# Padding folded into the bias on GpSimd, and a new order of projections, in a two-layer encoder kernel on eight cores

### Which function is being tuned?

```python
for l in range(DEPTH):                      # 2 layers, D_MODEL 1024, float32
    h = rmsnorm(x, norm_g[l])
    proj = jnp.einsum('bsd,de->bse', h, w_in[l])
    qa, ka, va, za, qb, kb, vb, zb, ga, gb = jnp.split(proj, split_idx, axis=-1)
    # A: 8 heads of 64, chunks of 64 rows, 8 chunks to the left, bias by clipped distance
    ya = chunked_relbias_attention(qa, ka, va, rel_bias[l])
    ya = jnp.einsum('bse,ed->bsd', ya * jax.nn.silu(za), w_a_out[l])
    # B: 8 query heads, 2 key heads, 1 chunk to the left, a sink in each softmax
    yb = sliding_window_sink_gqa(rope(qb), rope(kb), vb, sinks[l])
    yb = jnp.einsum('bse,ed->bsd', yb * jax.nn.silu(zb), w_b_out[l])
    merged = jax.nn.sigmoid(ga) * ya + jax.nn.sigmoid(gb) * yb
    x = x + jnp.einsum('bsd,de->bse', merged, w_out[l])
return rmsnorm(x, final_g)
# in chunked_relbias_attention, for each chunk of queries:
#   scores = q k^T * d**-0.5 + bias;  scores = where(valid, scores, -inf);  softmax;  p v
```

### What does the change do?

- The padding leaves TensorE. `qk` makes no matmul of ones with `pad_bc`; GpSimd adds the padding to the bias for each A unit (`with_pad`, into two buffers `bm`), one step ahead, and `maxes` reads that sum. The bias has two buffers in place of three, and layer 0 has three score buffers in place of four.
- The projections of layer 0 have a new order: those of pairs 1 run over steps 0 to 8; of the last pair two of three parts of the keys and one of two of the queries run in steps 18 to 21, the values in 22 to 25, and the rest in 26 and 27; branch B's last queries begin in step 38, and the z projections run in steps 44 to 62.
- In blocks 6 to 13 of layer 0 (the later A blocks and branch B's keys and values) ScalarE makes the high part and GpSimd the low part, mostly one step later; the steps of the splits move.
- In layer 0 the rotary scratch has two buffers, and a B unit waits for the part of the queries that it reads, not for the last part.
- In layer 1 all transposes of staged projections stand behind the first piece of the step. Before the gates a wait on the last low probabilities moves behind the gates, and one on the last projection behind the first gate.

```diff
...
 TAB_STEPS = 17
-MASK_STEPS = 13
+MASK_STEPS = 12
 PI2 = (6.25, 135 / 2 ** 12, 237 / 2 ** 20)
...
-def q_pieces(p):
-    return [add_piece(0, "Q", p, i, [("qA", p)], [None]) for i in range(2)]
+def q_pieces(p, parts=(0, 1)):
+    return [add_piece(0, "Q", p, i, [("qA", p)], [None]) for i in parts]
...
 spread(0, q_pieces(0), -1, -1)
-spread(0, k_pieces(0, 1) + q_pieces(1), 0, 7, KC - 1)
+spread(0, k_pieces(0, 1) + q_pieces(1), 0, 8, KC - 1)
 spread(0, k_pieces(0, 2) + v_pieces(0, 1, [0, 1, 2, 3]) + q_pieces(2), 9, 17)
-spread(0, k_pieces(0, 3) + v_pieces(0, 1, [4, 5, 6, 7]) + q_pieces(3), 20, 27)
+K3 = [add_piece(0, "K", 3, i, [("kA", 3)], [None]) for i in range(2)] + q_pieces(3, [0])
+spread(0, K3, 18, 21)
+spread(0, v_pieces(0, 1, [4, 5, 6, 7]), 22, 25)
+spread(0, [add_piece(0, "K", 3, 2, [("kA", 3)], [None])] + q_pieces(3, [1]), 26, 27)
 QB0 = kv_pieces(0) + qb_pieces(0, 0)
...
 spread(0, QB0[-1:], 37, 37)
-spread(0, qb_pieces(0, 1), 40, 44)
-spread(0, z_pieces(), 45, 61)
+spread(0, qb_pieces(0, 1), 38, 43)
+spread(0, z_pieces(), 44, 62)
 V_FIRST[1] = v_pieces(1, None, HT[1])
...
+EARLY = 6
...
 SPLIT_AT = [{}, {}]
-for n, s in ((6, 1), (7, 3), (8, 7), (9, 9), (10, 15), (11, 20), (12, 26), (13, 27), (14, 29), (15, 31), (16, 37), (17, 38),
+for n, s in ((6, 3), (8, 6), (9, 10), (7, 13), (10, 15), (11, 19), (12, 26), (13, 26), (14, 30), (15, 32), (16, 35), (17, 36),
              (18, 41), (19, 42), (20, 46), (21, 47), (22, 49), (23, 50), (24, 52), (25, 53), (26, 56), (27, 58), (28, 60)):
...
 LATE0 = 29
+IN_A = range(EARLY, 14)
+LOW_AT = [{}, SPLIT_AT[1]]
+for s, some in SPLIT_AT[0].items():
+    for n in some:
+        LOW_AT[0].setdefault(s + (n in IN_A[:6] or n == IN_A[7]), []).append(n)
 LATE1 = W[1, "ab", 0]
...
     SPLIT_AT[1].setdefault(max(FIRST_USE[n] - 2, -2), []).append(n)
-EARLY = 6
...
 LOAD_AT[1][12] += range(OUT1, OUT1 + 4)
-BIAS_BUFS = 3
+BIAS_BUFS = 2
 BRANCH_ORDER = ((0, 0), (1, 0), (0, 1), (1, 1), (2, 0), (2, 1), (3, 0), (3, 1))
...
         ptb = [at(f"ptb{i}", [P, 2, 2, 2, P], F32R, 102 + 5 * i) for i in range(2)]
-        s_buf = [[at(f"s0{i}", [P, SW], F32, 146 + 2.5 * i) for i in range(4)],
+        s_buf = [[at(f"s0{i}", [P, SW], F32, 146 + 2.5 * i) for i in range(3)],
                  [at(f"s1{i}", [P, SW], F32, 176 + 2.5 * i) for i in range(3)]]
+        bm = [[at(f"bm{l}{i}", [P, SW], F32, kb) for i, kb in enumerate(at_)] for l, at_ in enumerate(((193, 153.5), (193, 92)))]
         bias = [at(f"bias{i}", [P, SW], F32, 188 + 2.5 * i) for i in range(BIAS_BUFS)]
-        rc = [at("rc0", [P, 512], F32, 80), at("rc1", [P, 256], F32, 100)]
-        rs = [at("rs0", [P, 512], F32, 82), at("rs1", [P, 256], F32, 186.5)]
+        rc = [[at(f"rc0{i}", [P, 512], F32, 80 + 4 * i) for i in range(2)], [at("rc1", [P, 256], F32, 100)]]
+        rs = [[at(f"rs0{i}", [P, 512], F32, 82 + 4 * i) for i in range(2)], [at("rs1", [P, 256], F32, 186.5)]]
         ya = at("ya", [P, HP, NB], F32, 178)
...
         corner = at("corner", [P, 2, CHUNK], F32, 195.5)
-        pad_bc = at("pad_bc", [P, SEQ], F32R, 196)
         pad_f = at("pad_f", [P, SEQ], F32, 196)
...
         def hi_engine(n):
-            return "act" if n <= 1 or n in OUT0_LATE or (n >= BEFORE1 and n % 2) else "pool"
+            return "act" if n <= 1 or n in IN_A or n in OUT0_LATE or (n >= BEFORE1 and n % 2) else "pool"
...
-        SPLIT_ORDER = [n for n in range(BEFORE1) if not whole(n)] + [n for s in sorted(SPLIT_AT[1]) for n in SPLIT_AT[1][s]]
+        SPLIT_ORDER = [*range(EARLY), *(n for s in sorted(SPLIT_AT[0]) for n in SPLIT_AT[0][s]),
+                       *(n for n in range(LATE0, BEFORE1) if not whole(n))] + [n for s in sorted(SPLIT_AT[1]) for n in SPLIT_AT[1][s]]
         NTH = {n: i for i, n in enumerate(SPLIT_ORDER)}
...
+        def rotated(n):
+
+            l = PIECES[n].l
+            return [v[l][(ROPE_NO[n] if l == 0 else 0) % len(v[l])] for v in (rc, rs)]
+
         def rows_of(u):
...
         A_UNITS = [t for t in UNITS if t.which == "A"]
+
+        def bm_no(t):
+
+            return A_UNITS.index(t) + 1
+
+        def bm_of(t):
+            return bm[t.l][t.i % 2]
...
                         former = last_of_head(h - BIAS_BUFS)
-                        if former.i == s:
-                            sp.wait_ge(mx_done, former.g + 1)
+                        if former.i == s + 1:
+                            sp.wait_ge(bm_done, bm_no(former))
                             load_bias(h)
...
                 pool.wait_ge(pad_in, 16)
-                step(pool.tensor_scalar(pad_bc[:, :], pad_f[:, :], 1.0, 1.0, ALU.mult, ALU.mult))
                 for i, m in enumerate(QT[0]):
-                    step(pool.tensor_scalar(mask_b[0:CHUNK, i, CHUNK:P], pad_bc[0:CHUNK, m * P - CHUNK:m * P].bitcast(F32),
+                    step(pool.tensor_scalar(mask_b[0:CHUNK, i, CHUNK:P], pad_f[0:CHUNK, m * P - CHUNK:m * P],
                                             1.0, 1.0, ALU.mult, ALU.mult))
...
                 pool.tensor_tensor(ends, ends, corner[:, :, :], ALU.add).then_inc(bias_set, 1)
+
+            def with_pad(t):
+
+                w, k0 = len(t.keys) * P, t.keys[0] * P
+                pool.wait_ge(bias_set, head(t) + 1)
+                wait(pool, mx_done, t.g - 1)
+                pool.tensor_tensor(bm_of(t)[:, 0:w], bias[head(t) % BIAS_BUFS][:, SW - w:SW], pad_f[:, k0:k0 + w],
+                                   ALU.add).then_inc(bm_done, 1)
...
                 for s in range(STEP0[l], STEPS[l]):
-                    for t in units[FIRST_B[l]:]:
-                        if t.i == s + 1:
-                            sinks_of(t)
+                    if 0 <= s + 1 < FIRST_B[l]:
+                        with_pad(units[s + 1])
                     if l == 1:
...
                         probs(units[s])
+                    if FIRST_B[l] <= s + 1 < len(units):
+                        sinks_of(units[s + 1])
                     for h in range(l * HEADS + BIAS_BUFS, (l + 1) * HEADS):
-                        if first_of_head(h).i == s + (2, 1)[l]:
+                        if first_of_head(h).i == s + 2:
                             corners(h)
...
                         for n in SPLIT_AT[l].get(s, ()):
-                            split(n)
+                            split_hi(n)
+                        for n in LOW_AT[l].get(s, ()):
+                            split_lo(n)
...
                         mm = pe.transpose(turned(n)[:, cb, j * P:j * P + P],
-                                          rc[x.l][:, j * wide + cb * P:j * wide + cb * P + P], ident[:, :])
+                                          rotated(n)[0][:, j * wide + cb * P:j * wide + cb * P + P], ident[:, :])
                 mm.then_inc(rt_ps, 1)
...
                         q, k = q1_st[:, 2 * t.p + t.u], k_st[1][t.p][t.u]
-                    own, k0 = (len(t.keys) - 1) * P, (t.keys[0] - KT[t.l][0]) * P
-                    for a, b in ((0, 384), (384, own + P)):
+                    w, k0 = len(t.keys) * P, (t.keys[0] - KT[t.l][0]) * P
+                    for a, b in ((0, 384), (384, w)):
                         dst = scores_psum(t)[:, a:b]
                         pe.matmul(dst, q[:, 0, :], k[:, k0 + a:k0 + b], start=True, stop=False)
-                        if a < own:
-                            end = min(b, own)
-                            pe.matmul(scores_psum(t)[:, a:end], ones[:, :], pad_bc[:, t.keys[0] * P + a:t.keys[0] * P + end],
-                                      start=False, stop=False)
                         mm = pe.matmul(dst, q[:, 1, :], k[:, k0 + a:k0 + b], start=False, stop=True)
...
                     return
-                if t.m == QT[t.l][0] and t.p % 2 == 0:
-                    half = t.p // 2
-                    last = PN[t.l, "QB", half, 2 if t.l == 0 else 0]
-                    pe.wait_ge(pj_out, max(OUT_NO[last], OUT_NO[PN[t.l, "KV", 0, 6]]))
+                if t.p % 2 == 0 and (t.l == 1 or t.m % 2):
+                    of = PN[t.l, "QB", t.p // 2, (t.m - NA) // 2 if t.l == 0 else 0]
+                    pe.wait_ge(pj_out, max(OUT_NO[of], OUT_NO[PN[t.l, "KV", 0, 6]]))
                 wait(pe, mx_done, t.g if t.i == FIRST_B[t.l] else t.g - 1)
...
                         qk(units[s])
-                    if l == 1:
-                        for n in staged_at(l, s - 1):
-                            if n not in ROPE_NO:
-                                turn(n)
-                    for n, first, end in FILL[l].get(s, ()):
-                        piece(n, first, end)
-                    if l == 1:
-                        for n in staged_at(l, s - 1):
-                            if n in ROPE_NO:
-                                turn(n)
+                    for i, (n, first, end) in enumerate(FILL[l].get(s, [(None, 0, 0)])):
+                        if n is not None:
+                            piece(n, first, end)
+                        if i == 0 and l == 1:
+                            for m in staged_at(l, s - 1):
```

(26 more changed lines are left out.)

### Where does the old version spend its time?

One profiled execution on the slowest core, in us unless ns is written; L12 is line 12 of the kernel. 1 busy time (PEld: TensorE's weight loads), 2 busy tenths in 40 slices (PEclk: granted clock), 3 DMA queues, 4 the chain that ended last, 5 costly groups with the idle time before them and its releaser, 6 DMA issues.

```text
span 789.7 us, 12781 instructions; the slowest of 8 cores (782.8 to 789.7 us)
## 1 busy us (share of the span) xinstructions
PE 760.2 (96%) x5004; PEld 724.1 (92%) x5004; DVE 390.7 (49%) x983; ACT 290.4 (37%) x696; POOL 294.7 (37%) x278
## 2 busy tenths in 40 slices
PE   8899999899999799998999999999999999989996
PEld 7899999899999799998999999999888889978985
DVE  4864675645577787777511111112146245463432
ACT  4624664544555455555311011111312234443302
POOL 1404551331541555768455442381660032111100
PEclk9999999999999999999999999999999999999998
DMA  8334215111201131112122220323723063745760
GB/s 257 93 85 163 90 44 146 58 30 38 76 6 50 54 108 35 58 52 72 54 60 74 81 81 27 117 72 94 252 107 84 21 212 114 246 158 207 267 240 27
DMA packets 25117, 81.15 MB, mean 103 GB/s; under 512 B 3777, under 2 KB 3777, under 8 KB 25058
## 3 DMA queue, kind: packets, MB, share of 16 engines
q1 hardware_dynamic: 25058, 80.34, 31.4%
HBM read 79.76 MB, written 5.82 MB: 108 GB/s over the span
## 4 chain that ended last, share of the span: by engine, by line
PE 85%; DVE 7%; ACT 2%; POOL 2%; issue 2%; DMA 1%; DVEq 0%; ACTq 0%; POOLq 0%
PE acc L823 20%; PE acc L825 20%; PE acc L824 20%; PE acc L868 5%; PE acc L955 3%; PE acc L940 3%; PE acc L1100 2%; PE acc L1089 2%; PE acc L915 2%; PE acc L910 2%; DMA w_raw<-weights 1%; PE acc L928 1%; PE acc L961 1%; PE acc L944 1%; POOL w_lo L728 1%
## 5 line engine op out<-in xcount | busy, mean ns | idle before, releaser
L823 PE MATMUL acc<-hTb,w_hi 128*128 128x320 f32 x576 | 179.6, 312 | 1.9 <-POOL w_lo L728 1.2
L825 PE MATMUL acc<-hTb,w_lo 128*128 128x320 f32 x576 | 179.4, 312 | 0.0
L824 PE MATMUL acc<-hTb,w_hi 128*128 128x320 f32 x576 | 179.3, 311 | 0.0
L728 POOL TENSOR_TENSOR w_lo<-w_raw,w_hi 128x1024 fp32r<-128x1024 f32 x59 | 142.0, 2407 | 4.9
L722 POOL TENSOR_SCALAR w_hi<-w_raw 128x1024 fp32r<-128x1024 f32 x59 | 67.8, 1149 | 138.2 <-DMA w_raw<-weights 134.8
L823 PEld LDWEIGHTS acc<-hTb,w_hi 128*128 128x128 f32 x576 | 109.5, 190 | 2.5 <-POOL w_lo L728 1.4
L824 PEld LDWEIGHTS acc<-hTb,w_hi 128*128 128x128 f32 x576 | 109.4, 190 | 0.0
L825 PEld LDWEIGHTS acc<-hTb,w_lo 128*128 128x128 f32 x576 | 109.3, 190 | 0.0
L777 POOL TENSOR_SCALAR s<-s,small 128x640 f32<-128x640 f32 (+1 forms) x48 | 37.6, 782 | 164.3 <-DVE small L1531 164.3
L823 PE MATMUL acc<-w_hi,hTb 128*128 128x256 f32 (+1 forms) x256 | 77.5, 303 | 1.2 <-DVE hTb L1414 0.6
L825 PE MATMUL acc<-w_hi,hTb 128*128 128x256 f32 (+1 forms) x256 | 76.7, 300 | 0.0
(11 more groups left out here) (215 smaller groups left out, 1618.2 us busy)
## 6 DMA issues: line engine op xcount, KB each, us to landing
w_raw<-weights SPq DMA_DIRECT2D x96, 512.0 KB, 4.6
wy_raw<-weights SPq DMA_DIRECT2D x12, 512.0 KB, 5.2
bias<-bias_dram SPq DMA_DIRECT2D x16, 320.0 KB, 4.8
xt<-x SPq DMA_DIRECT2D x8, 512.0 KB, 11.5
bias_dram<-ext_dram SPq DMA_DIRECT2D x1, 2560.0 KB
xr<-x SPq DMA_DIRECT2D x5, 512.0 KB, 9.5
wo_raw<-weights SPq DMA_DIRECT2D x4, 512.0 KB, 9.9
wx_raw<-weights SPq DMA_DIRECT2D x4, 512.0 KB, 9.0
```

The lines of the kernel that those rows point to most:

```text
L728: pool.tensor_tensor(lo, raw, hi.bitcast(F32), ALU.subtract).then_inc(lo_pool, 1)
L823: pe.matmul(dst, stat[0], mov[0], start=first, stop=False)
L824: pe.matmul(dst, stat[0], mov[1], start=False, stop=False)
L825: return pe.matmul(dst, stat[1], mov[0], start=False, stop=last)
```

### How long did it take before?

| | before |
|---|---|
| median of 3 runs | 788.67 us (787.66 to 789.01) |
| the profiled execution | 791.5 us, span 789.7 us on the slowest core |
| PE busy | 760.2 us (96%), 5004 matmuls |
| DVE / ACT / POOL busy | 390.7 (49%) / 290.4 (37%) / 294.7 us (37%) |
| chain that ended last | PE 85%, DVE 7%, ACT 2%, POOL 2%, issue 2%, DMA 1% |

### Faster or slower?

New time over old: 1.0173, so slower.

The changed kernel took 826.38 us in the median of its four timed runs (802.07 to 858.77), against 788.84 us (787.66 to 789.02). The ratio is 1.0173, with a 95% interval of 1.0148 to 1.0197, so the kernel is 1.7% slower. The profiled run took 802.07 us. It was forecast at 776 us.

The account below looks back on a forecast made before the run. TensorE was taken to bound the kernel in layer 0's attention. From 788.7 us, less 9.2 for padding matmuls and 5 for gaps, plus 1.5 of new waits, came 776 us, range 770 to 782.

Parts of the forecast that it names:

- The padding matmuls are worth 9.2 us, nearly all on the path: Layer 0's attention: taking 48 wide and 40 narrow padding matmuls off TensorE saves 9.2 us, nearly all setting the end.
- the forecast's prices: Layer 0's padding matmuls on TensorE: about 150 ns for each of 384 columns, about 50 ns for each of 128.
- the narrow ones: The 40 padding matmuls of 128 columns on TensorE, priced at about 50 ns each.
- The new order gains 5 us in the gaps: TensorE's idle time and lower clock in the stretches from 145, 205 and 250 us: 5 of 8 us won back.
- The gap at 145 us: Stretch from 145 us, two steps without projections: TensorE idle for 2.1 us, the 0.92 clock costing another 1.2 us.
- New waits of 1.5 us for the two late low parts: Last pair's query block behind step 20's scaling, branch B's last low part ending step 27: 1.5 us for both.
- The additions on GpSimd stay off the path: 48 padding additions of about 1.5 us each, one step ahead on a mostly idle GpSimd, should not delay the end.
- The strongest way to the other side: GpSimd's queue delays maxima; half of layer 0's 40 steps lose 0.8 us: about 792 us; chance of slower 0.04.

Follow-up runs that it names:

- the second measurement of the changed kernel: The changed kernel run once more with no edit, beside the kernel before: median 800.07 us (798.14 to 809.4), ratio 1.0136 (1.0113 to 1.0159).
- run 6: Not a run number: the words "in another run 6 and 7" mean cores 6 and 7, in the changed kernel measured again without edit, median 800.07 us.

### Why was the prediction wrong?

Forecast were 776 us and a faster kernel; it is 1.7% slower (ratio 1.0173, 1.0148 to 1.0197). **The main cause of the measured slowdown is a hold of TensorE's clock at 0.81 of full speed on a pair of cores: 158.9 us long in the profiled run, it makes them end at 800 us while the other six end near 786 us.** It came in five runs of five of the changed kernel, and in none of 26 of the kernel before. And without it the change would have gained nothing either: undisturbed cores (mean clock of 0.975 or more) took 786.1 us against 785.2 us. Each weight block is split into a high and a low part, and new waits for the low parts of three blocks ate most of the gain. Of the 26 us between the forecast and the 802 us of the first measurement, the hold is about one half and the gain that did not come the other. With those three parts made by VectorE at the ends of steps 19 and 26, in place of GpSimd at the ends of steps 20, 26 and 27, the same kernel took 781.59 us, ratio 0.9907 (0.9888 to 0.9925), with undisturbed cores at 777.8 us.

Point by point:

- **The padding matmuls are worth 9.2 us, nearly all on the path: about right as work, wrong on the path.** With the padding alone moved to GpSimd, undisturbed cores stood at 785.3 us against 785.2 us; with the new order in both kernels, taking the matmuls out brought 4.4 us (790.5 to 786.1). As work they were priced about rightly: with the new order step 28 begins at 200.2 us without them and at 204.9 us with them, 4.7 us, where the forecast's prices make 5.3 for the 28 units before it. (Records 120 ns shorter would price the narrow ones at 30 ns and not 50, and all at 8.4 us.) But in the steps in which TensorE waited for a low part or a short chain afterwards, less work in front made the wait longer, and the additions themselves held up a low part and, with the padding alone moved, two maxima (1.6 us of TensorE's waits).
- **The new order gains 5 us in the gaps: wrong in sign.** With the order alone (the padding still added by TensorE), undisturbed cores took 790.5 us, 5.3 us more than before. The gap at 145 us did shrink in the changed kernel (2.1 to 0.5 us idle), and a larger wait opened in step 20: 4.1 us with the order alone. A second one, for which the forecast had nothing, stands at the beginning of layer 1: 2.5 to 2.8 us, until VectorE has made the low part of the first queries, on every core of the kernels with the new order and in neither with the old one.
- **New waits of 1.5 us for the two late low parts: the right waits, sized five times too small.** They were 4.2 us in step 20 and 3.8 us before step 29. Moving the first to VectorE alone brought undisturbed cores to 782.6 us, moving the two of the second alone to 782.4 us, and both 777.8 us: 8.3 us in all. Behind each of them the granted clock fell to half (1.2 GHz) on all eight cores, and in step 20 matmuls then stood 0.27 us apart in place of 0.15; with the three parts moved both falls were gone. The kernel before has such falls too, the one at 155 to 158 us on all its cores, so they are not all a new cost. The sum also should have followed the queue: behind step 20's scores come the maximum, the exponential, the scaling (0.8 us) and then the low part (2.3 us), while the projection that needs it is due after two thirds of the step's projections.
- **The additions on GpSimd stay off the path: their length was right (1.54 us against 1.5), the conclusion wrong.** One stands between the two low parts of branch B's blocks: the longest wait outside step 20 was 1.7 us with the order alone, and the one before step 29 was 3.8 us with the additions. The Trainium skill, page "GPSIMD Engine Reference", section 3.1, puts `tensor_tensor` with its two inputs at about 2.6 cycles for an element, as a floor of the read port; at the 1.2 GHz of the same section that is, as an estimate, 2.2 us for 1024 elements and 1.4 us for 640. The trace agrees roughly: the low part over 1024 elements took 2441 ns and the addition over up to 640 took 1539 ns.
- **Not in the forecast: the clock.** Nothing in it allowed for a clock between half and full. What the runs show of its cause is which parts it comes with: with the order alone, 0 runs of 4 were held; with the padding alone, 0 of 9; with both, 5 of 5; with both but not the wait in step 20, 1 of 7; with both but not the wait before step 29, 2 of 10; with both and neither wait, 0 of 3. So it comes regularly only with the padding off TensorE and both waits in place. That the waits matter is less sure than the counts: the two kernels with one wait removed ran on another chip than the second measurement of the changed kernel, and in that measurement the hold began at 172 us, before the second wait came. In the three traces that show one, it began between 5 and 85 us behind the last stretch at half clock, so no restart is seen to set it off. Why the mixture brings it, and why it takes one pair (4 and 5 from 293 us, in another run 6 and 7 from 172 us), is not shown. A tie to how the cores stand against each other in time is possible, and no run varied that.
- **The strongest way to the other side was given as 792 us, from GpSimd's queue delaying the maxima.** In the changed kernel the queue did its harm through low parts and not maxima: VectorE waited for the sum of bias and padding on none of the eight cores, and with the three parts moved it waited 0.2 us in total. With the padding alone moved it did wait, 3.4 us, and TensorE 1.6 us for the maxima behind it. The time itself went beyond 792 us by the clock.

The Trainium skill, page "TensorE: Matmul & The Clock Gate", section "Seeing it yourself", tells of a peak-current limiter that takes a whole die to 13/16 of the clock once three of its cores run dense matmuls. The level agrees: the records say 0.8125. The rest does not hold here: in the changed kernel TensorE is busy for over 75 of the 77 us from 73 to 150 us on all eight cores, at a granted clock of 1.00; later cores 4 and 5 alone were held, and cores 6 and 7 of the same die kept a mean of 0.985 and 0.991. By that rule, the kernel before, busy for 96% of its span, would have been held as well, in all its runs.

### What carries over to other kernels?

Before adding up what leaves the busiest engine, follow for each step the last of its waits: where a helper engine's product comes late, less work on the busy engine turns into waiting, and a wait of about 4 us was paid again here in the half clock behind it. When an operation is moved onto a helper, look at what stands behind it in that helper's queue, and at whether an engine with room (here VectorE, half of its time idle, 1.22 us for a low part against 2.4 us) can make the one result that is due next. On eight cores, read every core's span and clock first: a metric that is the slowest core's can move by 14 us for something that six of the cores never see.

### What did the runs show of the hardware that was not expected?

- The granted clock has a third level beside half and full: 0.8125, held by two neighbouring cores together for 158.9 us in one run, and in another in two pieces of 35 and 121 us on core 6 with a stretch of half clock between them. At this level the gates' matmuls fall from 139 to 124 in 20 us: a clock lower by 19% costs 11% of them (161 ns from one to the next in place of 144).
- How often it comes depends on the program: five runs of five against none of 26, of which three and twelve ran on the same chip beside each other. It always took a pair of neighbouring cores, and not always the same one.
- Two edits that each removed one wait of about 4 us brought some 3.6 us on the undisturbed cores, and with them the hold came in 3 runs of 17 (on another chip). The gain for the metric was far larger than for the single core: a ratio of 1.0136 for the changed kernel against 0.9973 and 0.9964, these two taken from runs without the hold.
